# The exponentials of the attention on ScalarE: one beat earlier

**Profiler page.** How to read it: one execution, slowest core, us unless ns; L and a number is a source line. 1 busy time by engine, 2 the same in 40 slices (tenths; PEclk the granted TensorE clock), 3 DMA queues, 4 the chain that set the end, 5 groups by cost and what they waited for, 6 DMA issues and landing times.

```text
span 2565.6 us, 19336 instructions
## 1 busy us (share of the span) xinstructions
PE 1880.6 (73%) x5234; PEld 832.6 (32%) x5234; DVE 1692.7 (66%) x3772; ACT 554.7 (22%) x1375; POOL 1523.2 (59%) x1562
## 2 busy tenths in 40 slices
PE   6879977677777545686667678677777777777776
PEld 3444444443232212233333234335322322222222
DVE  0327885785999546557779657576968786554444
ACT  1432223221121102212222112222222211111111
POOL 2005564666777444566656656466677777677774
PEclk8979988898999867898889888888989999999999
DMA  9919997999999999899899999789999999999998
GB/s 340 342 68 355 402 343 245 352 403 389 385 409 409 402 393 376 319 394 406 329 405 380 362 374 398 272 306 389 362 381 409 409 409 409 369 410 410 409 410 320
DMA packets 295970, 939.88 MB, mean 366 GB/s; under 512 B 30692, under 2 KB 44360, under 8 KB 295864
## 3 DMA queue, kind: packets, MB, share of 16 engines
q0 software_dynamic: 222496, 809.28, 81.3%
q1 hardware_dynamic: 71304, 127.38, 13.6%
q10 hardware_dynamic: 2064, 2.00, 0.2%
HBM read 936.55 MB, written 2.00 MB: 366 GB/s over the span
## 4 chain that ended last, share of the span: by engine, by line
DMA 26%; DVE 22%; PE 19%; POOL 15%; issue 8%; ACT 4%; SPq 1%; DVEq 0%; ACTq 0%
DMA vbuf<-in_peer_v_dram,eidx 11%; DVE ubuf L2152 10%; DMA ubuf<-in_peer_u_dram,eidx 9%; POOL vbuf L2209 7%; POOL ubuf L2209 7%; PE ysum L1239 7%; PE bank L953 4%; DMA wring<-in_w_mod_dram 3%; DVE acc L2145 2%; PE bank L1172 2%; PE bank L1205 1%; DMA wring<-in_w_in_dram 1%; SPq L849 1%; PE bank L896 1%; ACT hT L1362 1%
## 5 line engine op out<-in xcount | busy, mean ns | idle before, releaser
L1239 PE MATMUL ysum<-vbuf,diag 128*128 128x512 f32 x2364 | 1199.4, 640 | 360.2 <-DMA vbuf<-in_peer_v_dram,eidx 257.8
L2152 DVE CUSTOM_DVE_ANT_0 ubuf<-ubuf,h_bank 128x1024 f32<-128x1024 f32 x768 | 910.1, 1219 | 365.4 <-DMA ubuf<-in_peer_u_dram,eidx 348.9
L2209 POOL DMA_INDIRECT ubuf<-in_peer_u_dram,eidx x768 | 743.6, 968 | 590.3 <-DVE dot L2152 245.9
L2209 POOL DMA_INDIRECT vbuf<-in_peer_v_dram,eidx x768 | 766.2, 998 | 403.0 <-issue 191.4
L1239 PEld LDWEIGHTS ysum<-vbuf,diag 128*128 128x128 f32 x2364 | 435.6, 200 | 1077.7 <-DMA vbuf<-in_peer_v_dram,eidx 588.1
L1626 ACT ACTIVATE act_dot<-dot 128x4 f32<-128x4 f32 x192 | 39.4, 205 | 1258.6 <-DVE dot L2152 1257.2
L2145 DVE SCALAR_TENSOR_TENSOR acc<-vbuf,coef,acc 128x1024 f32<-128x1024 f32 x171 | 219.4, 1283 | 68.0 <-DMA vbuf<-in_peer_v_dram,eidx 57.2
L1637 ACT ACTIVATE diag<-ident,coef 128x128 f32<-128x128 f32 x591 | 201.5, 393 | 246.7 <-DVE coef L2157 198.7
L953 PE MATMUL bank<-wring,hT 128*128 128x512 f32 (+1 forms) x432 | 194.7, 608 | 20.2 <-DMA wring<-in_w_in_dram 10.6
L953 PEld LDWEIGHTS bank<-wring,hT 128*128 128x128 f32 x432 | 86.5, 203 | 124.2 <-issue 99.9
L896 PE MATMUL bank<-wring,cond 128*32 128x512 f32 x288 | 53.3, 878 | 59.2 <-DMA wring<-in_w_mod_dram 52.4
(11 more groups left out here) (287 smaller groups left out, 1304.9 us busy)
## 6 DMA issues: line engine op xcount, KB each, us to landing
wring<-in_w_mod_dram SPq DMA_DIRECT2D x19, 2048.0 KB, 18.9
wring<-in_w_in_dram SPq DMA_DIRECT2D x11, 2048.0 KB, 19.7
wring<-in_w_out_dram SPq DMA_DIRECT2D x7, 2048.0 KB, 19.0
wring<-in_peer_w_q_dram SPq DMA_DIRECT2D x7, 2048.0 KB, 18.7
ubuf<-in_peer_u_dram,eidx POOLq DMA_INDIRECT x768, 8.8
vbuf<-in_peer_v_dram,eidx POOLq DMA_INDIRECT x768, 8.8
wring<-in_w_in_dram SPq DMA_DIRECT2D x4, 1664.0 KB, 16.4
ubuf<-in_w_mod_dram SPq DMA_DIRECT2D x3, 2048.0 KB, 14.5
```

The lines of the kernel that those rows point to most:

```text
L1239: mm = pe.matmul(ysum[:, b, :], diag[:, (n - 1) % DIAGS, :], vbuf[:, pick % V_SLOTS, 512 * b:512 * b + 512], start=first and r == rows[0], ...
L2152: dve.tensor_tensor_reduce(ubuf[:, n % U_SLOTS, :], ubuf[:, n % U_SLOTS, :], h2_bank[:, :, :].rearrange("p b n -> p (b n)"), 1.0, 0.0, ALU ...
L2209: pool.indirect_dma_start(buf[:, n % slots, :], None, rows, bass.IndirectOffsetOnAxis(eidx[:, t % 2, p:p + 1], 0))\
```

**Timings so far.**

| what | value |
|---|---|
| time, median of 3 runs | 2570.84 us (2569.37 to 2576.28) |
| span of the profiled execution | 2565.6 us; its own time is not recorded apart from the three runs |
| TensorE matmuls busy | 1880.6 us (73%) |
| VectorE busy | 1692.7 us (66%) |
| GpSimd busy | 1523.2 us (59%) |
| ScalarE busy | 554.7 us (22%) |
| memory read and written | 366 GB/s over the span |
| chain that ended last | DMA 26%, VectorE 22%, TensorE 19%, GpSimd 15%, issue 8%, ScalarE 4% |

**Reference program.**

```python
s = jnp.einsum('bqhn,bkhn->bhqk', qn, k_nope) + jnp.einsum('bqhr,bkr->bhqk', qr, k_rope)
p = jax.nn.softmax(s.astype(jnp.float32) * sm_scale, axis=-1)      # 4 heads, 128 queries, 128 or 384 keys
return jnp.einsum('bhqk,bkhv->bqhv', p.astype(v.dtype), v)
...
a = jnp.einsum('td,thkd->thk', xb, u_tab[eb])                      # 128 picked rows of u per token
coef = gb.astype(xb.dtype) * jax.nn.gelu(a)
return jnp.einsum('thk,thkd->td', coef, v_tab[eb])                 # 128 picked rows of v per token
```

**Modification.** ScalarE gives up its turn (`yield`) after the exponentials instead of ahead of them. The exponentials of a tile thus belong to the beat of the scores and row maxima, and the following beat is empty on ScalarE. The other engines' lists, the banks and the semaphores' counts are the same.

```diff
                 for t in TILES[m]:
                     _, cc = tok(m, t)
-                    yield
                     act.wait_ge(row_max_ready, nth("row_max", t))
                     for h in range(HEADS):
                         key = ("sc", t, h)
...
                                        bias=stat[:, 4 + h:5 + h], accum_out=stat[:, 8 + h:9 + h])\
                            .then_inc(bank_free[slot(*key)], 1)
                         act.wait_ge(bank_free[slot(*key)], use(*key) + 1)
+                    yield
                     yield
                     for h in range(HEADS):
                         if h >= 2 and h % 2 == 0:
```

**After the run.** Run time went down by 1.1%.

The kernel went from 2571.78 us (median of 4, 2569.37 to 2576.28) to 2543.98 us (median of 4, 2540.04 to 2547.13): 27.8 us less, a ratio of 0.9887 with a 95% interval of 0.987 to 0.9905. The forecast was 2556 us, with 2546 as the lower end of its range. The direction was right, and the gain was twice as large as forecast. In this and the later sections the six tiles of attention are numbered in order of time; tile 1 is the one beside the modulation's weights, and tiles 2 and 3, then 5 and 6, are the two denoising tiles of one layer. What the prediction calls the second tile, with the wait of 4.9 us, is tile 3.

The account below looks back on a forecast made before the run. VectorE's program order, with 29.9 us of waits at the reciprocal, was taken to bound the attention; 18.1 us from four tiles plus the rest of 4.9 us after 2.0 gave 21 us, two thirds 14 us: 2556 us, range 2546 to 2567.

Parts of the forecast that it names:

- What bounds the attention's stretches: Attention tiles: VectorE's program order sets the pace, not transfers; DMA engines busy 0.73, against 1.03 in search and gathers alone.
- The move into ScalarE's idle time: Table load and exponentials, 4.2 us, move from 381.98 to 371.1, into ScalarE's idle time, ending before the dots at 380.5.
- Four waits: VectorE's waits at the reciprocal in four attention tiles fall away whole: 5.2 + 4.4 + 5.5 + 3.0 = 18.1 us.
- The first tile counted as nothing: First attention tile, beside weight loads: nothing counted for VectorE's 6.9 us wait at the reciprocal.
- A third taken off for the gathers behind: Gathers are the limit right after attention and lose part of the gain: two thirds of 21 us taken, 14 us.
- ScalarE's tables: Exp load moves early; even with a new Gelu load of 1.28 us behind, ScalarE ends before the dots do at 380.5.
- The growth of the third tile's square-root wait: Retention's square root, directly behind the maxima, moves from 410.17 to about 412.2, taking back 2.0 of 4.9 us.
- The way to a slower kernel: ScalarE, awaiting row maxima, delays Gelu, diagonals, square roots and adds table loads: 2 us net per tile, 2583 us; slower 0.06.
- TensorE's banks counted as no addition: TensorE's 20.7 us of waits for banks the exponentials hold gain on the same stretch, not in addition.

**Why the prediction had the direction right and the size too small.**

The main cause is VectorE's wait at the softmax's reciprocal. In the old order ScalarE began a tile's exponentials only behind the Gelu and the diagonals of one group of expert picks (in the first tile, behind a block of modulation weights), and VectorE, which runs its list in order, stood still for 29.9 us in six waits, one in each tile of attention. Taking the exponentials one beat earlier left 2.2 us of that, and the kernel became 27.8 us faster (2571.78 to 2543.98 us). With the wait put back by four late exponentials on constants, and the banks free early, the kernel took 2575.24 us against 2572.28 us (median of 23 runs of the kernel before): no gain. With the wait gone and TensorE waiting 17.4 of its 20.7 us for the scores' banks as before, it took 2543.01 us: the whole gain.

- **What bounds the attention's stretches: right.** The prediction said that VectorE's program order sets the pace there and that the transfers, at a share of 0.73, do not. When the waits went, the same 70 instructions of VectorE in the stretch of the last two tiles took 60 us instead of 70, and the transfers' share rose to 0.85.
- **The move into ScalarE's idle time: right.** The prediction said that ScalarE would do the table load and the exponentials, 4.2 us, before VectorE has done the dots of the next group of picks. In the second of the six tiles they end at 370.5 and the dots only at 376.7. Four waits were to vanish whole and did.
- **The first tile counted as nothing: wrong.** The reason given was that it runs beside weight loads. With this tile alone changed the kernel took 2564.03 us against 2572.28 us, 4.6 to 10.5 us less. That transfers run beside a tile does not say that they bound it: VectorE's wait there was the longest of the six (6.9 us), and 4.7 us of it went. The weights took a part: right behind it VectorE waited 1.76 us instead of 0.03 for a block of the modulation, and 0.95 us of that came back at the next block.
- **A third taken off for the gathers behind: wrong, and the largest miss.** The sum stood at 21 us, and 7 us were taken off because gathers are the limit right after. With the five later tiles alone changed the kernel took 2547.53 us, 24.2 us less (18 to 30). VectorE started the same instruction 12.1 us earlier ahead of some 600 us of search and gathers and 11.9 us earlier behind them. The reading of this, not tested by a run of its own: such a stretch starts earlier and lasts as long as before, because its gathers start earlier too. GpSimd's idle time ahead of the gathers of u is put down to VectorE's dots more than to anything else (245.9 of 590.3 us before, 235.9 of 575.8 after). (The subtraction is also rounded down: 14 us off 2570.84 us is 2556.8, not 2556.)
- **ScalarE's tables: missed on both sides, 2.7 us in favour of the change.** The prediction took the new Gelu load to be hidden. It starts only when the dots are there and cost VectorE 1.34 us in each of two tiles (1.61 us of wait instead of 0.27) and some tenths in two others. It did not see that the square root's load would move ahead of its sums, which gave 1.34 us in each of four tiles (0.33 us of wait instead of 1.67). The growth of the third tile's square-root wait was forecast as 2.0 us and was 2.0 (0.33 to 2.33). The way to a slower kernel that the prediction named, 2 us in each tile from held-back functions and table loads, came true by 2.7 + 2.0 = 4.7 us in all, less than the 5.4 us gained at the square roots.
- **TensorE's banks counted as no addition: right.** The 20.7 us of waits for the scores' banks lie on the same stretch; putting 17.4 us of them back cost nothing.

The sum by the measured terms is 27.7 us of waits at the reciprocal, plus 4 x 1.34 - 2.0 = 3.4 us at the square roots, less 2.7 us at the Gelus: 28.4 us, against 27.8 us measured. Counted from the forecast's 14 us, what it lacked is 7 us not lost to the gathers, 4.7 us of the first tile and 2.7 us of tables. The agreement within 1 us is in part luck. The waits are those of one execution of each kernel, and the spans of these two are 25.5 us apart; between the attention's tiles VectorE's lead also moves by some 2 us either way. Its largest move was at a wait on a transfer of weights, 5.14 us before and 12.16 after, where a lead of 23.4 us was cut to 16.4; 70 us earlier it had been 18.4. The cause of these moves is open.

**What to carry to other kernels.**

When engines walk in order through one shared list, look for work of a lightly loaded engine (ScalarE was busy for 22%) that stands behind unrelated work and that a busier engine waits for: the rows to read are the waits of the busier engine at its next step, and the first estimate of the gain is their sum. That another resource limits the stretch that follows was no reason to take anything off in this kernel: two gather stretches of 600 and 470 us kept the lead to within 0.7 us. Ask instead which waits behind do not move earlier with the change, as a transfer that starts for another reason. When a change moves a function between others on ScalarE, list the table loads before and after, and see for each whether it starts ahead of its data or only when the data is there.

**What the runs showed of the hardware that was not expected.**

The same table load cost nothing or all of its 1.28 us, by where it stood. In the trace of the changed kernel, behind the exponentials of the second tile, ScalarE stayed idle for 6.32 us until the dots were there and only then loaded the Gelu's table (376.81); in other places (the square root's at 379.54, the Gelu's at 404.96) the load ran at once and only the function waited for the data. The runs show both, not what decides between them.

A switch of tables took the load and hardly more: in the third tile the exponentials end at 403.42, the square root's load starts at 403.44, the function at 404.74, and the Gelu's load at 404.96. The Trainium skill, on the page "ScalarE: Activation LUTs", section "What ACT_TABLE_LOAD costs", gives about 1283 ns for the load and another 1380 ns of drain for every switch. The load's 1283 ns agree with this trace; the 1.30 us from load to function leave no room for the drain here, so the measurement decides: 1.3 us.
